# Recurrence levels in pairs between dense products, with the state update before the first pair

### Which function is being tuned?

```python
def step(S, inp):                     # one chunk of one head
    q_c, k_c, v_c, g_c = inp
    b = jnp.cumsum(g_c, axis=2)
    diff = b[:, :, :, None, :] - b[:, :, None, :, :]
    decay = jnp.where(causal, jnp.exp(jnp.where(causal, diff, 0.0)), 0.0)
    attn = jnp.einsum('bhik,bhjk,bhijk->bhij', q_c, k_c, decay)
    o = (jnp.einsum('bhij,bhjv->bhiv', attn, v_c)
         + jnp.einsum('bhik,bhkv->bhiv', q_c * jnp.exp(b), S))
    b_last = b[:, :, -1:, :]
    S = (jnp.exp(b_last[:, :, 0, :])[..., None] * S
         + jnp.einsum('bhjk,bhjv->bhkv', k_c * jnp.exp(b_last - b), v_c))
    return S, o
...
u = rms_norm(h, norm_mix_w[i])
proj = u @ w_in[i]                    # q, f, i, z of HGRN2; q, k, v, z, low rank of GLA
...
y = jnp.concatenate([y_h, y_g], axis=-1) @ w_out[i]
h = h + y
e = rms_norm(p[i] @ ple_proj[i], ple_norm_w[i])
gate = sigmoid(rms_norm(h, ple_gate_norm_w[i]) @ ple_gate_w[i] + ple_gate_b[i])
h = h + gate * e
return rms_norm(h, final_norm_w)
```

### Which lines change?

The hooks of a recurrence are placed anew. The state update moves from behind step 15 of slab 0 to behind step 5 of slab 1, directly before levels 0 and 1; levels 2 and 3 follow behind step 13 of slab 1, levels 4 and 5 behind step 5 of slab 2, and level 6 stays behind step 10 of slab 2. VectorE's and ScalarE's programs are as they were.

```diff
-            def levels(R, ls):
-                return {k: (lambda l=l: level(R, l)) for k, l in ls}
...
+            def two_levels(R, l):
+                level(R, l)
+                level(R, l + 1)
+
             def rec_hooks(R, nb, h):
-                return [{7: lambda: k_transpose(R), 15: lambda: state_update(R, nb, h)},
-                        levels(R, ((2, 0), (6, 1), (10, 2), (14, 3))),
-                        levels(R, ((2, 4), (6, 5), (10, 6)))]
+                def first_levels():
+                    state_update(R, nb, h)
+                    two_levels(R, 0)
+
+                return [{7: lambda: k_transpose(R)},
+                        {5: first_levels, 13: lambda: two_levels(R, 2)},
+                        {5: lambda: two_levels(R, 4), 10: lambda: level(R, 6)}]
```

### What does the profiler show before the change?

The page is one execution under the profiler, slowest core; times in us unless marked ns, Lnnn a source line. Parts: engine busy times, 40 slices in busy tenths (PEclk is TensorE's granted clock), DMA queues, the critical chain, the costliest instruction groups (busy, mean ns, idle before and its releaser), DMA issues.

```text
span 2189.4 us, 30587 instructions
## 1 busy us (share of the span) xinstructions
PE 2175.6 (99%) x10418; PEld 1821.7 (83%) x10418; DVE 1520.5 (69%) x3019; ACT 1014.7 (46%) x1759; POOL 96.8 (4%) x148
## 2 busy tenths in 40 slices
PE   9999999999999999999999999999999999999997
PEld 8888888888888888888888888888888888888886
DVE  7577777775666577766667565557667777768886
ACT  7454545444334354444445343335354445446554
POOL 1001011110000000000000000000110000000000
PEclk9999999999999999999999999999999999999998
DMA  9435665565432322232322545335576543332443
GB/s 338 170 102 163 171 178 168 165 177 145 125 99 86 97 69 87 85 126 81 115 99 93 173 152 141 98 108 145 187 250 235 173 163 115 121 123 98 159 161 127
DMA packets 100015, 310.27 MB, mean 142 GB/s; under 512 B 11360, under 2 KB 16736, under 8 KB 99168
## 3 DMA queue, kind: packets, MB, share of 16 engines
q1 hardware_dynamic: 88288, 248.42, 33.7%
q0 software_dynamic: 11648, 60.83, 10.9%
HBM read 284.04 MB, written 75.50 MB: 164 GB/s over the span
## 4 chain that ended last, share of the span: by engine, by line
PE 98%; DVE 1%; ACT 1%; issue 0%; DVEq 0%; ACTq 0%
PE acc L740 27%; PE acc L742 27%; PE acc L741 27%; PE lv L833 3%; PE so L842 1%; PE so L845 1%; PE so L822 1%; PE ms L742 1%; PE ms L741 1%; PE ms L740 1%; PE ms L811 1%; PE tr L741 1%; PE tr L742 1%; PE tr L740 1%; PE tr L857 0%; PE tr L807 0%
## 5 line engine op out<-in xcount | busy, mean ns | idle before, releaser
L740 PE MATMUL acc<-act_hi,w_lo 128*128 128x512 f32 (+1 forms) x2656 | 1063.0, 400 | 0.7 <-DVE work L2058 0.7
L742 PE MATMUL acc<-act_hi,w_hi 128*128 128x512 f32 (+1 forms) x2656 | 1033.9, 389 | 0.0
L741 PE MATMUL acc<-act_lo,w_hi 128*128 128x512 f32 (+1 forms) x2656 | 1033.4, 389 | 0.0
L742 PEld LDWEIGHTS acc<-act_hi,w_hi 128*128 128x128 f32 x2656 | 498.6, 188 | 104.9
L740 PEld LDWEIGHTS acc<-act_hi,w_lo 128*128 128x128 f32 x2656 | 499.7, 188 | 99.2 <-issue 3.9
L741 PEld LDWEIGHTS acc<-act_lo,w_hi 128*128 128x128 f32 x2656 | 500.0, 188 | 95.5 <-issue 1.7
L1049 ACT CAST w_hi<-w_raw 128x1024 fp32r<-128x1024 f32 x347 | 350.7, 1048 | 444.1 <-PE acc L742 357.5
L1537 DVE TENSOR_TENSOR w_lo<-w_raw,w_hi 128x1024 fp32r<-128x1024 f32 x347 | 410.7, 1220 | 104.4 <-ACT w_hi L1049 101.2
L1121 ACT ACTIVATE work<-work 128x512 f32<-128x512 f32 x120 | 75.7, 630 | 148.2 <-DVE work L1593 147.4
L1063 ACT ACTIVATE work<-work 128x512 f32<-128x512 f32 x95 | 60.1, 632 | 136.8 <-DVE work L1573 136.8
L1607 DVE COPY_PREDICATED work<-mask_sb,lv 128x256 f32<-128x256 uint8 x168 | 88.8, 529 | 7.3
(11 more groups left out here) (323 smaller groups left out, 2186.8 us busy)
## 6 DMA issues: line engine op xcount, KB each, us to landing
w_raw<-in_slabs SPq DMA_DIRECT2D x316, 512.0 KB, 4.5
w_sums<-in_slabs POOLq DMA_DIRECT2D x48, 512.0 KB, 6.3
w_raw<-w_sums SPq DMA_DIRECT2D x32, 512.0 KB, 4.2
work<-e_scratch SPq DMA_DIRECT2D x56, 256.0 KB, 2.8
t_sums<-y_scratch POOLq DMA_DIRECT2D x24, 512.0 KB, 6.8
feat<-in_x_feat SPq DMA_DIRECT2D x8, 1024.0 KB, 11.7
e_scratch<-work SPq DMA_DIRECT2D x32, 256.0 KB, 5.9
w_sums<-w_sums POOLq DMA_DIRECT2D x16, 512.0 KB, 3.9
```

The source lines that it names most:

```text
L740: nc.tensor.matmul(ps, lhs_lo, rhs_hi, start=start, stop=False)
L741: nc.tensor.matmul(ps, lhs_hi, rhs_lo, start=False, stop=False)
L742: return nc.tensor.matmul(ps, lhs_hi, rhs_hi, start=False, stop=stop)
```

### How fast was the old version?

| | before |
|---|---|
| time, median of 3 runs | 2191.18 us (2191.1 to 2193.63) |
| span of the profiled execution | 2189.4 us |
| PE busy | 2175.6 us (99%) |
| DVE busy | 1520.5 us (69%) |
| ACT busy | 1014.7 us (46%) |
| share of PE in the chain that ended last | 98% |
| mean granted TensorE clock | 0.997 of full speed |

### Did it help?

The kernel now needs 1.3% more time.

The changed kernel takes 2220.91 us (median; 2217.86 to 2226.7), against 2191.32 us for the kernel before in the same comparison: a ratio of 1.0133 with a 95% interval of 1.0121 to 1.0145. The profiled execution took 2217.86 us, the fastest of its four.

The account below looks back on a forecast made before the run. It took TensorE to bound the kernel, 2175.6 of 2189.4 us busy; 16 us lost to waits and the rest, less 3 won from fewer hooks, added 13 us to 2191.18: 2204 us, range 2191 to 2215.

Parts of the forecast that it names:

- strongest counter-case: VectorE ready a few tenths sooner in most heads, TensorE never waits, only switches remain: 2188 us; faster 0.07, within 0.2% 0.15.
- the sum: Whole kernel: 7 x 0.8 + 7 x 0.3 + 8 x 0.7 + 14 x 0.1 + 1 = 16 us lost, 3 won: 13 us.
- the waits at level 3: TensorE waits for VectorE's inputs: 0.8 us in first-half HGRN heads, 0.3 in second-half ones, 0.7 in GLA heads.
- the gain: Four hooks fewer in each of 24 recurrences, about 0.03 us each, return 2 to 3 us on TensorE.
- The 0.7 us: Level 3 in GLA heads: inputs took 8.8 us against about 8.1 us of TensorE work, 0.7 us lost a head.
- The 0.8 us of the first half's HGRN heads: Level 3 there: low weights wait for ScalarE's casts, so these heads lose about 0.8 us each.
- The wait at the HGRN readouts: Level 4 comes 1.9 us later, using up the last mask's 2 us before the readout: 0.1 us a head, 14 heads.

### Why the kernel became slower, and where the prediction failed

**The main cause, shown.** A recurrence makes its scores in seven levels, and VectorE prepares the inputs of each. The state update was placed six steps later on TensorE, and VectorE's fixed program waits for it before it does the state chain (the new state from the update's result), the low weights (the low part of a coming slab's weights), and the inputs of levels 2 and 3. Level 3 then finds its inputs missing in each of 24 recurrences: 16.8 us by the distances of starts (12.3 us by the list of waits), and about 19.6 us with what is lost right behind the waits. With the update put back alone the kernel took 2192.6 us against 2191.94 before, with no wait at a level; with the update 0.68 us sooner, 2202.5 us and 2.9 us at levels; with the update late and the levels one at a time, 2233.3 us; with TensorE's order as changed and VectorE's state chain taken behind the inputs of level 3, 2195.9 us. The Trainium skill says, in "PSUM — Partial Sum Buffer", section "Engine vs sequencer instructions", that VectorE's queue is strictly first in, first out; the VectorE rows shown for the changed kernel agree, since nothing behind the wait for the update (3.97 us in that head) started before it. So the pairs, and the place of the products on TensorE, cost little by themselves. What costs is the order on VectorE: the inputs of level 3 end 7.75, 8.4, 8.8 and 9.8 us after the update's start (HGRN heads of the second and the first half, GLA heads of the second and the first half), while TensorE reaches level 3 after 7.5, 7.7, 8.1 and 8.5 us.

**Direction and mechanism were right.** The forecast was slower, by a wait at level 3 because VectorE's in-order work stands behind the update. Its strongest counter-case, that VectorE would be ready in time, did not come about in any recurrence.

**The size was wrong: 13 us forecast, 29.6 us measured.** The step that failed is the sum: it put the waits at level 3 too low, the gain too high, and left two kinds of wait out. Its terms in turn, by the profiled executions, whose span grew by 26.5 us:

- The waits at level 3 were put at 13.3 us (0.8 us in the first half's HGRN heads, 0.3 in the second's, 0.7 in the GLA heads). They were 16.8 us: 0.8, 0.3, but 1.2 to 1.4 us in the GLA heads of the first half. The 0.7 us was worked out from a GLA head of the second half, where it held (0.74); in the first half one more chunk enters the update and the chain (eight and four instructions instead of six and three), and no row of that half's GLA heads was read. The count also took seven HGRN recurrences a half where there are eight. The dense products behind each of these waits came another 0.10 to 0.14 us late, 2.8 us in all, which the sum did not have.
- The 0.8 us of the first half's HGRN heads came out by luck. It was put down to low weights that wait for ScalarE's casts, as they did in most of these heads before. In the changed kernel they do not wait: they follow the state chain at once (337.63 in the head shown), and the inputs come 0.66 us later than in the second half because of the extra chunk.
- Fewer hooks were to give back 3 us, at 0.03 us each. With the pairs alone, 72 hooks fewer gave 1.2 us between the updates and the last levels, 0.017 us each; at that price the 96 of the change give 1.6 us (an estimate). That kernel still took 1.0012 of the time before, because its readouts start late, as the next term says.
- The wait at the HGRN readouts, which need the last mask, was put at 1.4 us: 14 times 0.1. It is there in exactly 14 recurrences, but it is about 0.19 us each, once 0.57 us, 3.1 us in all. The list of waits shows only the longest of them. Timeline of DVE and of PE in the kernel before, a readout of the second half, then the same in the changed kernel (PEld is TensorE's weight load):

```profile
1027.70 0.45 DVE L1607 COPY_PREDICATED work<-mask_sb,lv 128x256 f32<-128x256 uint8 x1
...
1030.17 0.38 PE L842 MATMUL so<-work 128*128 128x128 f32 x2
```

```profile
1050.72 0.45 DVE L1612 COPY_PREDICATED work<-mask_sb,lv 128x256 f32<-128x256 uint8 x1
...
1050.91 0.39 PE L742 MATMUL acc<-act_hi,w_hi 128*128 128x512 f32 x1
...
1051.22 0.30 PEld L842 LDWEIGHTS so<-work 128*128 128x128 f32 x2 [0.34 <-DVE work L1612]
1051.22 0.49 PE L842 MATMUL so<-work 128*128 128x128 f32 x2
```

Before, the last mask ended 2.0 us ahead of the readout; now it ends at 1051.17 and the readout starts 0.31 us after the dense product instead of 0.23 us, and its first two matmul instructions take 0.49 instead of 0.38 us. The three other kernels with pairs have the same 14; those with the levels one at a time have none. So this is the price of the pairs.
- A wait for an accumulator at the boundary of the halves, 1.75 us, was not in the sum. Timeline of PE in the kernel before, then in the changed kernel:

```profile
784.98 1.89 PE L822 MATMUL so<-work 128*128 128x256 f32 x8
786.73 0.50 PE L740 MATMUL acc<-act_hi,w_lo 128*128 128x512 f32 x1
```

```profile
800.70 0.39 PE L742 MATMUL acc<-act_hi,w_hi 128*128 128x512 f32 x1
802.68 0.50 PE L740 MATMUL acc<-act_hi,w_lo 128*128 128x512 f32 x1 [1.60 <-DVE work L1583]
```

VectorE finishes reading the accumulator as late as before, 1.93 us after the start of the last dense product of the slab (786.68 before, 802.63 after). Before, the eight products of a GLA update, 1.75 us, stood in just that time. Moved six steps on, they leave it empty. The wait stands in all four profiles in which the update was late, the one with VectorE's chain moved included, and neither in the kernel before nor in that with the update put back.
- Two waits at the transposes of a readout (1.42 and 2.14 us by distances) were not in the sum either. They go back to a weight load, as the timelines of ACT and DVE of the changed kernel, and PE's, show for the longer one:

```profile
362.65 1.05 ACT L1054 CAST w_hi<-w_raw 128x1024 fp32r<-128x1024 f32 x1 [3.51 <-DMA w_raw<-in_slabs]
...
363.74 1.23 DVE L1542 TENSOR_TENSOR w_lo<-w_raw,w_hi 128x1024 fp32r<-128x1024 f32 x1 [3.33 <-ACT w_hi L1054]
...
369.82 0.66 PE L857 MATMUL tr<-ident,work 128*128 128x128 f32 x4 [1.99 <-DVE work L1659]
```

The second half of the next slab's weights arrived late, ScalarE's cast waited 3.51 us for it, VectorE's low weights waited for the cast, and the readout's normalisation, behind them in VectorE's program, came too late for the transposes. The load was issued at 353.85, as soon as the low weights before it were done, and those stand behind level 4's mask, which the pairs move back; it took 8.8 us to land, where the median is 4.4 us. In all the kernels with pairs this load is issued 5.3 us ahead of the readout. In their profiles, in the HGRN heads, every load of it that took 8.0 us or more made PE wait 1.4 us or more: two in the changed kernel (8.0 and 8.8 us), one with the update put back (8.9 us), one with the update one step sooner (8.8 us), none with VectorE's chain moved, where none took over 6.0 us. In the kernel before it was issued about 7 us ahead, and one of 8.5 us cost PE 0.25 us. So the pairs brought the load too late for a slow landing. That is read from rows: no run moved the load alone, and why some loads land slowly was not looked into.

**What the sum leaves.** About 19.6 us at level 3, 3.1 at the readouts, 3.6 at the transposes and 1.8 at the boundary, less 1.6 for the hooks, make the 26.5 us by which the span of the profiled execution grew. The median lies another 3 us above the profiled execution, and no profile shows where. It may be more waits of the weight-load kind, since how long such a load takes differs from one execution to the next, but that stays open.

### What carries over to other kernels?

Before a product is moved later on a saturated engine, follow its consumer's program: an in-order engine that waits for it also delays everything that it does afterwards, and the first of those results that the saturated engine needs sets the deadline. Where such a wait can't be avoided, putting independent work in front of it, as with the low weights and the level inputs here, gave back 25 of 29.6 us without touching TensorE's order. Read the same price in every kind of iteration: one row of a second-half head did not stand for the first half. And look at what the moved product hid where it stood: 1.75 us of a wait for an accumulator came to light here when the update left its place.

### What did the runs show of the hardware?

Small float32 products between dense float32r ones cost little but their own time here: 0.44 us for a level, 0.90 us for two in a row. Putting two groups together saved about 0.02 us, seen only over a whole recurrence (0.04 to 0.07 us for three groups fewer). A wait of TensorE cost more than its listed length, since the list counts from an end of the product before that lies behind the start which the next one would have had: 0.62 us listed, 0.78 us between the starts, and 0.10 us more behind it. So a list of waits understates many short ones, 12.3 us of about 19.6 here, and it can leave them out: of 14 readouts that start about 0.19 us late or more it shows one.
